# One more lent place for weights in the first mixture of experts, and paired weight transfers in the two later ones

**Trace summary.** How to read it: one execution, slowest core, us unless ns; L and a number is a source line. 1 busy time by engine, 2 the same in 40 slices (tenths; PEclk the granted TensorE clock), 3 DMA queues, 4 the chain that set the end, 5 groups by cost and what they waited for, 6 DMA issues and landing times.

```text
span 1858.9 us, 30513 instructions
## 1 busy us (share of the span) xinstructions
PE 1398.1 (75%) x13578; PEld 794.4 (43%) x13578; DVE 493.6 (27%) x1002; ACT 242.5 (13%) x553; POOL 83.7 (5%) x93
## 2 busy tenths in 40 slices
PE   9999887666687799999656656568999756566665
PEld 5455533233334354666223323226867423323322
DVE  5864321111121159942000000004643101000001
ACT  3232211011211122411000000001001000000000
POOL 3100000000000032100000000000000000000000
PEclk9999998898899999999788778879999988878878
DMA  9656899999999996789999999999997999999997
GB/s 366 234 227 235 366 426 427 424 427 426 426 422 422 400 344 243 273 359 386 428 427 427 427 428 427 427 427 385 389 376 321 427 428 427 426 427 427 427 426 308
DMA packets 86247, 717.70 MB, mean 386 GB/s; under 512 B 5984, under 2 KB 10848, under 8 KB 49248
## 3 DMA queue, kind: packets, MB, share of 16 engines
q1 hardware_dynamic: 84688, 713.11, 92.7%
q10 hardware_dynamic: 1424, 2.56, 0.4%
HBM read 714.60 MB, written 1.05 MB: 385 GB/s over the span
## 4 chain that ended last, share of the span: by engine, by line
DMA 54%; PE 34%; DVE 5%; issue 2%; POOL 2%; ACT 1%; SPq 0%; ACTq 0%; DVEq 0%
DMA ring<-in_moe_w_down 28%; DMA ring<-in_moe_w_gate 11%; DMA ring<-in_w_down 10%; PE bank L1727 5%; PE bank L2577 4%; PE bank L511 4%; PE bank L1685 3%; PE bank L1676 3%; PE bank L1588 2%; PE bank L987 2%; PE bank L1018 2%; PE bank L655 1%; DMA room<-in_rows 1%; DMA ring<-in_w_gate 1%; PE bank L2337 1%
## 5 line engine op out<-in xcount | busy, mean ns | idle before, releaser
L1685 PE MATMUL bank<-ring,arena 128*32 128x256 f32 x3840 | 289.4, 456 | 182.9 <-DMA ring<-in_moe_w_up 115.4
L1727 PE MATMUL bank<-ring,arena 128*32 128x256 f32 x2976 | 230.5, 462 | 150.1 <-DMA ring<-in_moe_w_down 117.3
L1685 PEld LDWEIGHTS bank<-ring,arena 128*32 128x32 f32 x3840 | 142.3, 126 | 318.5 <-issue 132.0
L1727 PEld LDWEIGHTS bank<-ring,arena 128*32 128x32 f32 x2976 | 113.6, 129 | 256.8 <-issue 146.7
L1676 PE MATMUL bank<-ring,arena 128*32 128x512 f32 x976 | 128.5, 647 | 74.5 <-DMA ring<-in_w_up 31.3
L1800 DVE TENSOR_TENSOR arena<-arena,bank 128x128 f32<-128x128 f32 (+1 forms) x64 | 22.7, 355 | 512.1 <-PE bank L1685 504.9
L511 PE MATMUL bank<-ring,low 128*128 128x512 f32 (+1 forms) x352 | 151.0, 576 | 0.0
L1755 PE MATMUL bank<-arena 32*128 32x256 f32 x1024 | 92.4, 431 | 14.9 <-PE bank L1755 10.6
L1811 ACT ACTIVATE arena<-bank 128x256 f32<-128x256 f32 x64 | 24.6, 385 | 549.6 <-PE bank L1741 547.2
L1676 PEld LDWEIGHTS bank<-ring,arena 128*32 128x32 f32 x976 | 28.2, 114 | 151.9 <-issue 99.8
L511 PEld LDWEIGHTS bank<-ring,low 128*128 128x128 f32 x352 | 64.3, 190 | 64.8 <-issue 63.9
(11 more groups left out here) (321 smaller groups left out, 1322.9 us busy)
## 6 DMA issues: line engine op xcount, KB each, us to landing
ring<-in_moe_w_up SPq DMA_DIRECT2D x62, 2048.0 KB, 26.3
ring<-in_moe_w_down SPq DMA_DIRECT2D x62, 2048.0 KB, 27.1
ring<-in_moe_w_gate SPq DMA_DIRECT2D x58, 2048.0 KB, 26.7
ring<-in_w_up SPq DMA_DIRECT2D x31, 2048.0 KB, 24.2
ring<-in_w_down SPq DMA_DIRECT2D x31, 2048.0 KB, 25.7
ring<-in_w_gate SPq DMA_DIRECT2D x30, 2048.0 KB, 24.1
ring<-in_ada_w SPq DMA_DIRECT2D x24, 2048.0 KB, 13.4
ring<-in_attn_w_in SPq DMA_DIRECT2D x8, 2048.0 KB, 20.0
```

The lines of the kernel that those rows point to most:

```text
L1685: last = nc.tensor.matmul(GU[up][32 * j:32 * j + 32, 0:QW], xgT[:, x + kk, a:a + C], w[:, kq, j * QW:(j + 1) * QW], start=(kk == 0), stop= ...
L1727: last = nc.tensor.matmul(z_bank(M)[32 * j:32 * j + 32, 0:QW], act_s[:, kk, :], w[:, kq, j * QW:(j + 1) * QW], start=(kk == 0), stop=(kk = ...
```

**Starting point.**

- time, median of 3 runs: 1863.55 us (1860.94 to 1863.98)
- profiled execution: 1860.74 us, span 1858.9 us
- TensorE matmuls busy: 75% of the span
- DMA, mean rate: 386 GB/s, 717.70 MB
- DMA packets: 86247, of them under 8 KB 49248
- chain that ended last, by engine: DMA 54%, PE 34%, DVE 5%

**Task.**

```python
def hierarchical_moe(xn, ...):            # block 1
    ...                                   # top group of 4, top 2 of its 8 experts -> combine (256 x 32)
    for e in range(32):                   # w_gate, w_up: 1024 x 512, w_down: 512 x 1024
        h = jax.nn.silu(t @ w_gate[e]) * (t @ w_up[e])
        y = y + combine[:, e:e + 1] * (h @ w_down[e])

def ec_moe(h, w_router, w_gate, w_up, w_down):   # blocks 2 and 3
    aff = jax.nn.softmax(h @ w_router, axis=-1)
    g, idx = lax.top_k(aff.swapaxes(1, 2), 32)   # 16 experts, 32 rows each
    xs = h[idx]                                  # w_gate, w_up, w_down: 1024 x 1024
    a = jax.nn.silu(einsum(xs, w_gate)) * einsum(xs, w_up)
    y = einsum(a, w_down) * g
    return zeros.at[idx].add(y)
```

**Modification.** The first mixture keeps its gathered rows in one buffer of `xgT` only, so that the gather for the next group moves behind the fourth expert. The temporaries that stood in the `upper` part of the arena move into the half of `xgT` that this frees, and beside `silu_s`; `upper` becomes a fifth lent place, for item 6. Two small side tasks move by one expert to keep clear of the gather. In both later mixtures the two halves of a matrix of experts 4 to 13 go as one transfer of 32 KB per partition into two neighbouring slots. It is issued when both slots are free, and both halves wait for the whole of it; one slot is passed over (`gap`) where the pairs would begin at an odd slot.

```diff
-LENT = {0: {}, 1: {4: "room", 5: "arena", 8: "gate_rows", 9: "low"},
+LENT = {0: {}, 1: {4: "room", 5: "arena", 6: "upper", 9: "gate_rows", 10: "low"},
         2: ..., 3: ...}
-CTX_LOAD, CTX_TURN, UNITS, UNIT_TURN = 20, {21: 0, 23: 1}, {24: 0, 28: 1}, {25: 0, 27: 1}
+CTX_LOAD, CTX_TURN, UNITS, UNIT_TURN = 20, {21: 0, 22: 1}, {24: 0, 28: 1}, {25: 0, 26: 1}
+PAIRED = (4, 14)
+PAIRS = range(PAIRED[0] * 6 - 2, PAIRED[1] * 6 - 2)
...
+    def experts2(lent):
+        for i in range(6 * E2):
+            if i == PAIRS[0] and len(items) % 2:
+                items.append(("gap",))
+            if i not in lent:
+                items.append(("moe", i))
...
-        ring = [sb(f"ring{i}", [P, KD, NC]) for i in range(SLOTS)]
+        ring_all = sb("ring", [P, SLOTS, KD, NC])
+        ring = [ring_all[:, i, :, :] for i in range(SLOTS)]
...
+            if second:                       # the second half waits for the pair's arrival
+                landed_on[i] = landed_on[i - 1]
...
-        gate_s, up_s = carve(NC, at=UPPER), carve(NC)
-        rk_g, cm_g = carve(2 * T, GE), carve(2 * T, GE)
+        gate_s, up_s = (xgT[:, KD + 4 * n:KD + 4 * n + 4, :].rearrange("p a b -> p (a b)") for n in range(2))
+        rk_g, cm_g = (silu_s[:, P + n * 2 * T * GE:P + (n + 1) * 2 * T * GE].rearrange("p (a b) -> p a b", b=GE) for n in range(2))
...
+        def gathered_at(M, g):
+            return (g % 2) * KD if M.nf == 2 else 0
+
+        def gathers(M, e):
+            return e % GE == (GE - 2 if M.nf == 2 else GE - 1) and e < M.ne - GE
...
-                nc.scalar.activation(xgT[:, (g % 2) * KD + kk, :], XG[kk % 4][:, 0:GE * C], ACT.Identity, bias=bias,
+                nc.scalar.activation(xgT[:, gathered_at(M, g) + kk, :], XG[kk % 4][:, 0:GE * C], ACT.Identity, bias=bias,
...
-            if e % GE == 2 and e < M.ne - GE:
+            if gathers(M, e):
                 gather_pe(M, k, e // GE + 1, r)
...
+            def put_pair(i, rows_):
+                at = ring_place(M, i)
+                nc.sync.wait_ge(*released[at + 1 - SLOTS])
+                assert at % 2 == 0 and ring_place(M, i + 1) == at + 1
+                slots = ring_all[:, at % SLOTS:at % SLOTS + 2, :, :].rearrange("p s a b -> p (s a b)")
+                nc.sync.dma_start(slots.rearrange("p (k n) -> p k n", n=rows_.shape[2]), rows_).then_inc(arrived[at % SLOTS], 16)
+
+            def put_parts(i, n, what, x):
+                if M.stage > 1 and i in PAIRS:
+                    put_pair(i, src(what, x, None))
+                else:
+                    for part in range(n):
+                        put(i + part, src(what, x, part))
...
             if n == "upper":
-                return [(a2_s, 2 * len(att2)), (fourier_steps, FY_MM)] if stage == 2 else []
+                return {1: [(at_v, len(att1)), (at_m, len(att1))], 2: [(a2_s, 2 * len(att2)), (fourier_steps, FY_MM)], 3: []}[stage]
```

More of the change, by code:

```diff
@@ L157, in plan_items @@
     at["moe", 1] = len(items)
-    items += [("moe", i) for i in range(6 * E2) if i not in LENT[2]]
+    experts2(LENT[2])
     after = [[(8, 0), (8, 1)], [(9, 0)], [(9, 1), (10, 0)], [(10, 1), (11, 0), (11, 1)], [], []]
@@ L167, in plan_items @@
     at["moe", 2] = len(items)
-    items += [("moe", i) for i in range(6 * E2) if i not in LENT[3]]
+    experts2(LENT[3])
     return items, at
@@ L240, in transformer_blocks @@
         for i in range(len(items)):
+            if items[i][0] == "gap":
+                released[i] = released[i - 1]
+                continue
             if items[i][0] == "moe":
@@ L247, in transformer_blocks @@
                 released[i] = (item_done, n_done)
+        landed_on, n_landed = {}, [0] * SLOTS
+        for i in range(len(items)):
+            second = items[i][0] == "moe" and i > ITEM["moe", 1] and items[i][1] in PAIRS and items[i][1] % 2
+            if items[i][0] == "gap":
+                continue
+            if second:
+                assert i % 2 and items[i - 1][1] == items[i][1] - 1
+                landed_on[i] = landed_on[i - 1]
+            else:
+                n_landed[i % SLOTS] += 1
+                landed_on[i] = (arrived[i % SLOTS], 16 * n_landed[i % SLOTS])
         def wait_item(pe, i):
-            pe.wait_ge(arrived[i % SLOTS], 16 * (i // SLOTS + 1))
+            pe.wait_ge(*landed_on[i])
         first_loaded, const_loaded, ctx_loaded, half_loaded = (sem(n + "_loaded") for n in ("first", "const", "ctx", "half"))
@@ L1347, in transformer_blocks @@
         assert spare + 2 * T * E1 <= n_const + D + ROW_AT["b_router"]
-        assert arena_at[0] <= HEAD
+        def gathered_at(M, g):
+            return (g % 2) * KD if M.nf == 2 else 0
+        def gathers(M, e):
+            return e % GE == (GE - 2 if M.nf == 2 else GE - 1) and e < M.ne - GE
         lg_mm, rt_act, rt_dve, rk_mm = sem("logits_mm"), sem("route_act"), sem("route_dve"), sem("rank_mm")
@@ L1556, in ring_place @@
         def ring_place(M, i):
+            if M.stage > 1:
+                return place2_at[M.stage, i]
             return M.first + i - sum(1 for n in M.lent if n < i) + sum(1 for n in M.guests if n <= i)
+        place2_at = {}
+        for stage in (2, 3):
+            at = ITEM["moe", stage - 1]
+            for i in range(6 * E2):
+                if i in LENT[stage]:
+                    continue
+                while items[at][0] == "gap":
+                    at += 1
+                place2_at[stage, i] = at
+                at += 1
         def wait_moe_item(pe, M, i, r, k):
@@ L1561, in wait_moe_item @@
                 n = M.lent[i]
-                pe.wait_ge(lent_arrived[n], 16 * (M.stage - 1 if n == "upper" else M.stage))
+                pe.wait_ge(lent_arrived[n], 16 * M.stage)
                 return lent[n]
             at = ring_place(M, i)
+            if M.stage > 1:
+                wait_item(pe, at)
+                return ring[at % SLOTS].rearrange("p a b -> p (a b)")
             pe.wait_ge(M.arrived[at % SLOTS],
@@ L1581, in gather_pe @@
             if g:
-                pe.wait_ge(M.act, nth(M, GE * g - 1, 1, r, k))
-                pe.wait_ge(M.wT, nth(M, GE * g - 1, 1, r, k))
+                before = GE * g - (1 if M.nf == 2 else 0)
+                pe.wait_ge(M.act, nth(M, before, 1, r, k))
+                pe.wait_ge(M.wT, nth(M, before, 1, r, k))
             for kk in range(KD):
@@ L1602, in gather_dve @@
                 bias = zero_col[:, 0:1] if M.shift is None else M.shift[:, kk:kk + 1]
-                v.tensor_scalar(xgT[:, (g % 2) * KD + kk, :], XG[kk % 4][:, 0:GE * C], M.scale[:, kk:kk + 1], bias,
+                v.tensor_scalar(xgT[:, gathered_at(M, g) + kk, :], XG[kk % 4][:, 0:GE * C], M.scale[:, kk:kk + 1], bias,
                                 ALU.mult, ALU.add).then_inc(M.xg_dve, 1)
@@ L1642, in gate_pe @@
                 pe.wait_ge(M.xg_dve, nth_group(M, 4 * g + 2, 4, r, k))
-            if e % GE == GE - 1 and e < M.ne - GE:
+            if M.nf == 2 and e % GE == GE - 1 and e < M.ne - GE:
                 pe.wait_ge(M.xg_act, nth_group(M, 4 * (g + 2), 4, r, k))
@@ L1665, in up_mm_pe @@
             g, n = e // GE, KD // M.nf
-            x, a = (g % 2) * KD, (e % GE) * C
+            x, a = gathered_at(M, g), (e % GE) * C
             for part in range(M.nf):
@@ L1971, in load_expert @@
                 for up in range(2):
-                    for part in range(M.nf):
-                        put(place_up(M, e, up, part), src(up, x, part))
+                    put_parts(place_up(M, e, up, 0), M.nf, up, x)
             if e:
                 x = (r * (2 * GE)) + (e - 1)
-                for n in range(M.nd):
-                    put(place_down(M, e - 1, n), src(2, x, n))
+                put_parts(place_down(M, e - 1, 0), M.nd, 2, x)
         def load_one(i):
@@ L2017, in src @@
                 w = (moe_w_gate, moe_w_up, moe_w_down)[what][l, x]
-                return w.rearrange("(p k) n -> p k n", p=P)[:, 4 * n:4 * n + 4, :]
+                w = w.rearrange("(p k) n -> p k n", p=P)
+                return w if n is None else w[:, 4 * n:4 * n + 4, :]
             return src
```

**Estimate beforehand.** It took the three mixtures, most of the span, as bound by weight transfers on full DMA engines. About 4 us from paired transfers and near 0 from the first mixture gave 1859.5 us, range 1855 to 1865.

**After the run.** New time over old: 0.9952, so close to no change.

The changed kernel took 1853.84 us, the median of 8 runs (1848.56 to 1859.80), against 1863.57 us for the kernel before (8 runs, 1860.94 to 1864.34). The ratio is 0.9952, 95% interval 0.9940 to 0.9964: 6.7 to 11.2 us faster, where 4 us had been forecast. The profiled execution took 1848.56 us, the fastest of its eight, with a span of 1846.7 us; the two spans therefore lie 12.2 us apart, more than the medians' 9.7.

The account below looks back on a forecast made before the run.

Parts of the forecast that it names:

- the paired transfers: Later mixtures: sixty transfers become thirty of 4 MB with 32 KB a partition, saving 0.8% or 4.6 us, taken as 4.
- the sum "near 0": First mixture: about 1 us gained from one more early transfer, set against the copies of the gathered rows, nets near 0.
- the late gather: First mixture: row copies before the next gate product, about 1 us in each of 8 groups, hidden except at the start.
- The forecast's 9.6 ns: Fixed cost a packet, estimated by a line through 16 KB packets at 427 GB/s and 2 KB ones at 385 GB/s.
- Waiting for both slots: Later mixtures: waiting for a pair's second slot should cost nothing, as two other pairs, some 20 us, are queued.
- The eleventh place: Start of first mixture: one more early 2.1 MB transfer fills the first DMA gap; idle time mostly moves, about 1 us gained.
- The strongest way to the other side: Whole kernel: 427 GB/s is the ceiling whatever the packet, and late gather copies delay the first mixture, giving 1865 us.

**Why the prediction was wrong.**

The forecast was 1859.5 us, 1855 to 1865: 4 us from the paired transfers and nothing from the first mixture. The kernel took 1853.84 us, 9.7 us less than before. The paired transfers were right in mechanism, and near in size partly by luck. The step that failed is the sum "near 0" for the first mixture: put in without the pairs, the first mixture's part of the change took 1858.76 us for 1862.19 us, 3.4 us less (0.2 to 5.2). In that sum the late gather stood as a cost, and it was the gain. Nor did any term stand for the stages behind the mixtures, where waits and the granted clock moved.

**The main cause: the 32 KB packets, about half of the gain.** With the pairs put alone into the kernel before, it took 1857.32 us for 1862.19 us; the two later mixtures moved 430 GB/s for 427 and were 2.36 and 2.22 us shorter, 4.6 us. With the slots of a pair apart, so that the same thirty 4 MB transfers a mixture go in 16 KB packets, the rate was 427 GB/s and the time 1862.26 us: nothing gained. In the changed kernel these mixtures are 2.48 and 2.26 us shorter; 4.74 us over 7680 packets on 16 engines, 480 each, is 9.9 ns a packet, an estimate. The forecast's 9.6 ns came from taking the packets of the projection stretch, at 385 GB/s, for 2 KB each. In the trace before, from 1270 to 1320 us, about 3400 of them have 2 KB and 3000 have 4 KB, 3.0 KB on average; the same line drawn from there gives about 15 ns and 7 us, so that its 4 us came so near was partly luck. Waiting for both slots cost nothing, as said: the DMA engines stayed full (share 1.00).

**The eleventh place (one more early transfer): right that the idle time mostly moves, and the 1 us given to it was still too much.** In the changed kernel DMA idles 0.95 us in 195 to 200 us (2.75 before), but 3.9 us in 230 to 240 us, because the ring is full until the gate product of the fifth expert, behind the gather, frees a slot (the forecast put this on the fourth). Without the place but with the late gather the first mixture takes 455.99 us, with both 455.66 us: 0.3 us, no more than two profiles of the same first mixture differ.

**The late gather: wrong in sign.** The forecast had its copies stand between the gather and the next gate product, about 1 us in each of eight groups (seven gathers move), and delay a release at the start. In the timeline of TensorE with the late gather alone there is no wait at all between them (an idle wait would stand in brackets):

```profile
229.85 3.84 PE L1635 MATMUL bank<-arena,h 128*128 128x128 f32 x32
233.62 1.92 PE L1723 MATMUL bank<-ring,arena 128*32 128x512 f32 x16
236.34 1.92 PE L1723 MATMUL bank<-ring,arena 128*32 128x512 f32 x16 [0.80 <-ACT arena L1816]
```

Before, the gather stood ahead of the fourth expert and the gate product did wait for its copies:

```profile
218.25 3.84 PE L1588 MATMUL bank<-arena,h 128*128 128x128 f32 x32
222.63 1.92 PE L1676 MATMUL bank<-gate_rows,arena 128*32 128x512 f32 x16 [0.55 <-ACT arena L1595]
```

Moving it behind that expert lets the fourth expert's gate and up products and the third's down product run 4.4 us earlier. The slot of that down product is the one for which the full ring waited: the next transfer into it is issued 33.6 us after the first gather instead of 38.0, at a time when TensorE sets the pace and DMA was idle (share 0.67 in 225 to 230 us before). With this one gather moved and nothing else the first mixture takes 455.94 us for 458.17 in the profile; with the other six moved instead, 457.76. So 2.2 us come from one gather of seven, the only one that stands where the ring was full and DMA idle. In the 16 us from 30 us after the first gather on, DMA moves 390 GB/s with this gather alone late for 352 before, 0.6 MB more: 1.5 us of the 2.2; the other 0.7 us stays open. As whole kernels the two took 1859.46 and 1860.05 us against 1861.85 us, neither clear of scatter, so this rests on the profiles.

**Waits and the clock behind the mixtures: terms that were missing.** In the stage behind the first mixture, attention of block 2, the changed kernel gains 3.13 us, in the convolution's stage 1.62 us, with the same TensorE work. The first 48 projection products of block 2 in the timeline of TensorE, before, then after:

```profile
650.55 2.83 PE L511 MATMUL bank<-ring,gate_rows 128*128 128x256 f32 x12
655.23 9.72 PE L511 MATMUL bank<-ring,gate_rows 128*128 128x256 f32 x36 [1.85 <-issue]
```

```profile
647.81 7.39 PE L536 MATMUL bank<-ring,gate_rows 128*128 128x256 f32 x32
655.43 3.69 PE L536 MATMUL bank<-ring,gate_rows 128*128 128x256 f32 x16 [0.24 <-DVE arena L588]
```

Before, they take from 650.55 to 664.79 us, 14.2 us; in the changed kernel from 647.81 to 658.96 us, 11.2 us. Of these 3.1 us, 1.6 are the wait, 1.85 us for 0.24; for the longer one the profile names no releaser. The other 1.5 us are slower products. Windows of the kernel before, then of the changed kernel, at the same products (the clock is the third number from the end):

```profile
650.00:656.00 6.00, 4.02 (x20) 3.23 (x21) 4.26 (x7) 2.30 (x3) 2.35 (x3) 1.00 1.05 401
656.00:660.00 4.00, 4.00 (x12) 3.23 (x11) 1.44 (x4) 0.38 (x1) 1.01 (x1) 0.57 1.02 394
```

```profile
651.00:655.00 4.00, 3.91 (x19) 3.13 (x17) 1.48 (x4) 1.42 (x2) 2.10 (x3) 1.00 1.02 402
655.00:659.00 4.00, 3.76 (x18) 3.13 (x18) 2.06 (x6) 0.38 (x1) 1.01 (x1) 1.00 1.04 393
```

Before, the clock is at its lower level (1.2 of 2.4 GHz) for most of 656 to 660 us, in a stretch where TensorE sets the pace; in the changed kernel these products run at full clock. The three profiles with every gather late (the changed kernel, and without the pairs, with and without the eleventh place) show this stage at 190.2 us, the five others at 193.0 to 194.8. With only the first or only the other gathers late it is 193.0 and 193.1 us. With the first, a wait of 1.97 us for weights and the low clock at the same products (0.59 in 4 us) make it up. With the other six, the low clock at these products (0.57 in 4 us) is about half of it, a second stretch of low clock, 0.57 in 830 to 834 us, the rest. So in these profiles the stage is short only where all seven are late; one profile of each kernel can't tell a rule from chance, and why the clock falls there or doesn't is left open. The Trainium skill, "TensorE: Matmul & The Clock Gate", section "What's actually happening", says that the default state is throttled and activity releases the throttle. In the trace before, the first of these falls (0.50 at 636 to 642 us) follows a wait of 3.04 us for weights, and the second begins within 2 us behind the 1.85 us wait; but with the pairs alone the clock falls at the same products (0.57 in 656 to 660 us) with no wait over 0.55 us in the 10 us ahead of them, so such a wait just ahead is not what it takes.

In the convolution's stage the difference between the two is one row, 16 router products that take 3.56 us before and 1.93 us after, from the chains that ended last. Before, then after:

```profile
1403.98 3.56 PE bank L1376 x16
```

```profile
1395.66 1.93 PE bank L1406 x16
```

After, the lower clock falls on the filler products behind them (0.89 in 1390 to 1400 us), and the stage is not longer for it. Both profiles with 32 KB packets have this stage at 136.63 us, the six others at 138.0 to 138.3; what ties the two is open too.

**The sum.** In the two traces 2.97 + 3.13 + 2.48 + 1.62 + 2.26 us, less 0.26 at the start, make the 12.2 us. By medians the pairs alone gave 4.9 us and the first mixture's change alone 3.4 us, 8.3 us together, of the 9.7 measured; the intervals of the ratios (3.2 to 7.3, 0.2 to 5.2, and 6.7 to 11.2 us) allow a plain sum. The two traces give the first mixture and the stage behind it 6.1 us, the medians 3.4 us, so one profile may show more there than a typical run has. The strongest way to the other side, that 427 GB/s is a ceiling whatever the packet and that the late copies delay the first mixture, is refuted by the 430 GB/s and by the first mixture being shorter.

**What to carry to other kernels.**

Where the DMA engines are full, the time of a packet on two sizes in the same trace gives the fixed cost of one, and so what a larger packet is worth, if the packets of each size are counted and not taken from the program's rows; whether the packet or the transfer counts is told by making the two halves of the destination non-contiguous. Where a ring is full, find the one product whose slot the next transfer waits for, and ask of every reordering whether it comes earlier or later: here one gather of seven, moved by one expert, did more than another 2 MB of buffer. A stage in which TensorE sets the pace can move by some per cent (190.2 to 194.8 us here) with a wait and with where the lower clock falls, so a few microseconds there need several profiles before they are given to a change.

**What the runs showed of the hardware.**

By the times of the two later mixtures (4.74 us over 480 packets on each engine) a data packet of 16 KB costs about 9.9 ns beside its bytes, by the packets' own times (616 and 1219 ns) about 12 ns; going to 32 KB lifts a full set of 16 engines from 427 to 430 GB/s. Halving the number of transfers at the same packet size (30 for 60 in each later mixture; 961 small packets fewer in all) changed nothing that could be measured: 1862.26 us for 1862.19. The time to the first mixture alone varied from 191.2 to 197.4 us over eight profiles, of kernels that differ up to there in one early transfer at most.
